# Three adaLN groups accumulated on VectorE, and a router that reads the unscaled residual

## The diff under test

Groups 4, 8 and 9 leave TensorE's unit-by-unit products. For each of their units VectorE multiplies the 128x2048 weights by a column's conditioning value and adds them to an accumulator, once for either column (`mix`; ScalarE does one first product, `mixed_first`). TensorE then sums each accumulator over the partitions (`ada_sum`: eight 512-column products a group). Their units are loaded among the mLSTM and MLA weights. Layer 1's mixer now holds groups 4 (on VectorE), 5, 6, 7, and its routing window none; attention keeps group 10, one unit at every second step.

The router multiplies the raw residual by weights scaled with the gain (`router_weights`, `raw_logits`); the sums are scaled by `rstd` in one operation, and the shift's share comes from 16 one-column products (`shift_logits`) added in the unfolding. VectorE scales chunks 0 to 3 ahead of the picks and chunks 4 to 7 behind them; the transposes follow in that order, the counts take 5 products instead of 9, and the normalisation of the picked scores moves behind the first row numbers.

The diff, cut to its core:

```diff
+TURNS = [0, 2, 4, 1, 3, 5]
...
+        in_squares = [[(scratch[:, 0:2048], 0, 2048)], [(scratch[:, 2048:3072], 0, 1024), (view(13512, 1024), 1024, 2048)]]
+        in_keys = [[(view(5568, 2048), 0, 2048)], [(view(7616, 2048), 0, 2048)]]
+        in_latents = [[(hflat[:, 0:2048], 0, 2048)], [(hflat[:, 2048:3072], 0, 1024), (view(0, 1024), 1024, 2048)]]
+        ACC = {4: in_squares, 8: in_keys, 9: in_latents}
+        MIXED = tuple(ACC)
+        BESIDE = {c: (10, (c - 4) // 2) for c in range(4, 20, 2)}
+        COLUMNS_BESIDE = {21: 10}
...
+        def mixed_units(g, *rows):
+
+            for k in rows:
+                mixed_unit[g, k] = len(units)
+                add((A["w_ada"][g // 3, k * P:(k + 1) * P, (g % 3) * UNIT:(g % 3 + 1) * UNIT], 1, UNIT), UNIT,
+                    (acc_mixed, mixed_done[g, max(k, 1)]))
...
-        ADA_MIXER = [(), (4, 5, 6), (8, 9, 10), ()]
-        ADA_WINDOW = [(3,), (7,), (11,), ()]
+        ADA_MIXER = [(), (5, 6, 7), (10,), ()]
+        ADA_WINDOW = [(3,), (), (11,), ()]
...
                 for i in range(4):
                     add((w[:, i * 256:(i + 1) * 256], KC, 256), 2048, (qk_full, 2 * (i + 1)))
+                    if i:
+                        mixed_units(4, *((0, 1), (2, 3), (4, 5))[i - 1])
                 for i in range(4):
                     add((w[:, 1024 + i * 256:1024 + (i + 1) * 256], KC, 256), 2048, (v_full, NT * (i + 1)))
+                    if i == 0:
+                        mixed_units(4, 6, 7)
...
                 for i in range(3):
                     add((w[:, i * 256:(i + 1) * 256], KC, 256), 2048, (pl_full, NT * (i + 1)))
+                    mixed_units(8, *((0, 1), (2, 3, 4), (5, 6, 7))[i])
                 for i in range(4):
                     add((A["w_mla_qb"][j][:, i * 384:(i + 1) * 384], QL // P, 384), 1536, (qp_full, i + 1))
+                    mixed_units(9, 2 * i, 2 * i + 1)
...
+            def ada_sum(g):
+
+                pe.wait_ge(mrow_ready, g)
+                pe.wait_ge(mod_added, g)
+                pe.wait_ge(acc_mixed, mixed_done[g, KC - 1])
+                for c in range(2):
+                    for q in range(4):
+                        ap, a = [(ap, a) for ap, a, b in ACC[g][c] if a <= q * 512 < b][0]
+                        ins = mm(ps[7][32 * q:32 * q + 2, :], order[:, 4 - c:6 - c], ap[:, q * 512 - a:(q + 1) * 512 - a],
+                                 c == 0, c == 1)
+                ins.then_inc(ada_unit, KC)
...
+            def raw_logits(L, n, a, b):
+                pe.wait_ge(wra_ready, L + 1)
+                for k in range(a, b):
+                    pe.wait_ge(x_ready, 8 * n + k + 1)
+                    q = k % 4
+                    ins = mm(ps[5][32 * q:32 * q + 32, 0:TOK], w_ra[:, k, :, :].rearrange("p c e -> p (c e)"), xT[:, k, :],
+                             k < 4, k >= 4)
+                    if k >= 4:
+                        ins.then_inc(lg_full, 1)
+
+            def shift_logits(L, bank):
+                pe.wait_ge(mod_added, 3 * L + 2)
+                for c in range(2):
+                    for k in range(KC):
+                        ins = mm(bank[0:1, c * NE:(c + 1) * NE], mod[:, L, 24 + k, c:c + 1], w_rt[:, k, :], k == 0, k == KC - 1)
+                ins.then_inc(sr_full, 1)
+
+            def norm_routed(L, n):
+                if L == 0:
+                    norm(n)
+                    ada(2, 6, 7)
+                    ada_columns(2)
+                    shift_logits(0, ps[5])
+                    raw_logits(L, n, 0, KC)
+                else:
+                    for a, b in ((0, 2), (2, 4), (4, 6), (6, 7), (7, 8)):
+                        raw_logits(L, n, a, b)
+                        norm_squares(n, a, b)
+                    norm_mean(n)
+                pe.wait_ge(sr_ready, L + 1)
+                for t in range(NT):
+                    c = min(t, 1)
+                    mm(ps[4][:, t * NE:(t + 1) * NE], ones[0:1, :], shift_row[:, c * NE:(c + 1) * NE], t == 0, False)
+                pe.wait_ge(lg_ready, L + 1 + (L > 0))
+                for t in range(NT):
+                    c = min(t, 1)
+                    ins = mm(ps[4][:, t * NE:(t + 1) * NE], lg[:, t * P:(t + 1) * P], fold[:, c * NE:(c + 1) * NE], False, t == NT - 1)
+                ins.then_inc(rt_full, 1)
...
             def experts(L, n):
-                side(ps[6], w_rt, n)
-                for c in range(2 * NT):
-                    if c == 2:
-                        unfold(ps[6], L + 1 + (L > 0), rt_full)
+                def count_picks():
+                    pe.wait_ge(mask_ready, L + 1)
+                    pick = rt[:, 5, :]
+                    sums = ps[6][:, 64:64 + (NT + 1) * NE]
+                    mm(sums[:, NE:], ones[:, :], pick, True, False)
+                    mm(sums[:, 0:NE], tri[:, 0:P], pick[:, 0:NE], False, False)
+                    mm(sums[:, NE:NT * NE], tri[:, 0:P], pick[:, NE:], False, False)
+                    mm(sums[:, 2 * NE:], ones[:, :], pick[:, 0:2 * NE], False, False)
+                    mm(sums[:, NT * NE:], ones[:, :], pick[:, 0:NE], False, True).then_inc(pos_full, 1)
+
+                for c in TURNS:
+                    if c == 1:
+                        count_picks()
+                    pe.wait_ge(h_ready, 16 * n + (8 if c % 2 == 0 else 16))
+                    if c == 4:
+                        pe.wait_ge(rt_e, L + 1)
                     for k in range(4):
                         ins = pe.transpose(ps[c][:, k * P:(k + 1) * P],
                                            hT[:, 4 * (c % 2) + k, (c // 2) * P:(c // 2 + 1) * P], ident[:, :])
                     ins.then_inc(ht_full, 1)
 
                 for g in ADA_WINDOW[L]:
-                    ada(g, 4, 5)
-                pe.wait_ge(mask_ready, L + 1)
-                pick = rt[:, 5, :]
-                for t in range(NT + 1):
-                    for q in range(min(t, NT - 1) + 1):
-                        ins = mm(ps[6][:, 64 + t * NE:64 + (t + 1) * NE], tri[:, 0:P] if q == t else ones[:, :],
-                                 pick[:, q * NE:(q + 1) * NE], q == 0, q == min(t, NT - 1))
-                ins.then_inc(pos_full, 1)
-                for g in ADA_WINDOW[L]:
-                    ada(g, 6)
+                    ada(g, 4, 5, 6)
...
+            def mixed_first(g):
+
+                i = MIXED.index(g)
+                arrived(act, mixed_unit[g, 0])
+                for ap, a, b in ACC[g][0]:
+                    ins = act.activation(ap, slot(mixed_unit[g, 0])[:, a:b], ACT.Copy, scale=cond[:, 0, 0:1])
+                ins.then_inc(acc_set, 1)
...
+                bias = mod[:, L, 24:32, :]
+                shift_chunks(n, bias, 0, 2)
                 act.wait_ge(rt_full, L + 1)
-                act.activation(rt[:, 1, :], ps[6][:, 0:48], ACT.Exp, scale=-1.0).then_inc(rt_e, 1)
-                for c in range(2 * NT):
-                    act.wait_ge(ht_full, 2 * NT * L + c + 1)
-                    act.activation(htok[:, c // 2, :].rearrange("p (k q) -> p k q", k=KC)[:, :, (c % 2) * 64:(c % 2 + 1) * 64],
-                                   ps[c][:, :].rearrange("p (q k) -> p k q", k=KC), ACT.Copy).then_inc(ht_ready, 1)
...
+            def mix(g, *rows):
+
+                i = MIXED.index(g)
+                for k in rows:
+                    w = slot(mixed_unit[g, k])
+                    arrived(v, mixed_unit[g, k])
+                    for c in (1, 0):
+                        if c == 0 and k == 0:
+                            continue
+                        if c == 0 and k == 1:
+                            v.wait_ge(acc_set, i + 1)
+                        if c == 1 and k:
+                            v.wait_ge(acc_mixed, mixed_done[g, k - 1] - (len(ACC[g][0]) if k > 1 else 0))
+                        if c == 0 and k > 1:
+                            v.wait_ge(acc_mixed, mixed_done[g, k - 1])
+                        for ap, a, b in ACC[g][c]:
+                            if k:
+                                ins = v.scalar_tensor_tensor(out=ap, in0=w[:, a:b], scalar=cond[:, k, c:c + 1], in1=ap,
+                                                             op0=ALU.mult, op1=ALU.add)
+                            else:
+                                ins = v.tensor_scalar(ap, w[:, a:b], cond[:, k, c:c + 1], None, ALU.mult)
+                            ins.then_inc(acc_mixed, 1)
+
+            def scale_input(gain, lo, hi):
+                for k in range(lo, hi):
+                    for c in range(2):
+                        a, b = SPAN[c]
+                        v.scalar_tensor_tensor(out=hT[:, k, a:b], in0=xT[:, k, a:b], scalar=gain[:, k, c:c + 1], in1=rstd[:, a:b],
+                                               op0=ALU.mult, op1=ALU.mult).then_inc(h_scaled, 1)
...
+            def shift_copy(L, bank):
+                v.wait_ge(sr_full, L + 1)
+                v.tensor_copy(shift_row, bank[0:1, 0:2 * NE]).then_inc(sr_ready, 1)
+
+            def router_weights(L):
```

(147 more changed lines are left out.)

77 lines of the change are left out of this document (41 added, 36 removed).

## The program it belongs to

```python
def ada_mod(cvec, w, b):                       # once per layer, for c and for c_ctx
    m = jax.nn.silu(cvec) @ w + b              # w: 1024 x 6144
    return m.reshape(cvec.shape[0], 6, D_MODEL)

def modulate(h, shift, scale):
    return h * (1.0 + scale[:, None, :]) + shift[:, None, :]

for i in range(4):                             # mixers: pool, mLSTM, MLA, pool
    mod = ada_mod(c, w_ada[i], b_ada[i])
    h = modulate(rmsnorm(x, norm_mix[i]), mod[:, 0], mod[:, 1])
    x = x + mod[:, None, 2] * mixer(h)
    h = modulate(rmsnorm(x, norm_ffn[i]), mod[:, 3], mod[:, 4])
    x = x + mod[:, None, 5] * moe(h, w_router, b_router, wg[i], wu[i], wd[i])

def moe(x, ...):                               # 16 experts in 4 groups of 4
    scores = sigmoid(x @ w_router)
    sel = scores + b_router
    # the best group by the sum of its two best sel; in it the two best experts;
    # their scores, divided by their sum, weight silu(x @ wg) * (x @ wu) @ wd
```

## Baseline

| | before |
|---|---|
| median of three runs (lowest to highest) | 1325.13 us (1319.93 to 1325.91) |
| profiled execution | 1324.39 us, span 1322.7 us |
| TensorE busy | 1200.5 us, 91% of the span |
| VectorE busy | 383.4 us, 29% |
| ScalarE busy | 316.7 us, 24% |
| DMA | 389.57 MB, mean 295 GB/s |
| chain that ended last | TensorE 76%, DMA 10%, VectorE 5%, SyncE's queue 3%, issue 3%, ScalarE 2% |

### Its profile

The page is one execution under the profiler, slowest core; times in us unless marked ns, Lnnn a source line. Parts: engine busy times, 40 slices in busy tenths (PEclk is TensorE's granted clock), DMA queues, the critical chain, the costliest instruction groups (busy, mean ns, idle before and its releaser), DMA issues.

```text
span 1322.7 us, 24788 instructions
## 1 busy us (share of the span) xinstructions
PE 1200.5 (91%) x10404; PEld 697.5 (53%) x10404; DVE 383.4 (29%) x1218; ACT 316.7 (24%) x716; POOL 122.6 (9%) x188
## 2 busy tenths in 40 slices
PE   4788998789998899899978999999999997789996
PEld 2446544447885554654447643445465444565544
DVE  1345111340004522621132023341451115561113
ACT  1240111231124522211133211230411114401113
POOL 2000100210000000111020000000002111001101
PEclk9898999889999999899989999999999998989998
DMA  9999999794326873898979223891689987658993
GB/s 349 412 421 421 409 413 421 282 350 151 119 96 247 298 314 140 321 409 347 412 271 351 69 96 106 357 363 64 251 344 357 419 359 277 273 214 355 397 390 136
DMA packets 89708, 389.57 MB, mean 295 GB/s; under 512 B 10456, under 2 KB 38604, under 8 KB 53240
## 3 DMA queue, kind: packets, MB, share of 16 engines
q1 hardware_dynamic: 71568, 336.61, 65.2%
q0 software_dynamic: 17456, 51.07, 10.5%
q10 hardware_dynamic: 568, 0.23, 0.1%
HBM read 370.96 MB, written 27.96 MB: 302 GB/s over the span
## 4 chain that ended last, share of the span: by engine, by line
PE 76%; DMA 10%; DVE 5%; SPq 3%; issue 3%; ACT 2%; POOL 1%; POOLq 0%; DVEq 0%; ACTq 0%
PE bank L491 70%; DMA sb_ring<-in_w_ada 3%; PE bank L966 3%; SPq L449 2%; DMA slot_out<-sb_arena,sb_homes 2%; DMA sb_arena<-slot_out,sb_slots 2%; DMA sb_ring<-in_w_exp_up 2%; POOL sb_arena L2132 1%; DVE sb_xT L1994 1%; PE bank L984 1%; DMA slot_out<-sb_arena 1%; DMA sb_arena<-token_rows,sb_rows 1%; PE bank L894 0%; DVE sb_arena L1954 0%; PE bank L1017 0%
## 5 line engine op out<-in xcount | busy, mean ns | idle before, releaser
L491 PE MATMUL bank<-sb_ring,sb_arena 128*32 128x256 f32 (+1 forms) x6112 | 449.9, 429 | 17.3 <-DMA sb_ring<-in_w_exp_down 8.0
L491 PEld LDWEIGHTS bank<-sb_ring,sb_arena 128*32 128x32 f32 x6112 | 212.5, 111 | 197.8 <-issue 108.0
L491 PE MATMUL bank<-sb_arena 128*128 128x128 f32 (+11 forms) x776 | 140.7, 361 | 10.9 <-DVE sb_arena L1840 7.0
L491 PE MATMUL bank<-sb_ring,sb_hT 128*128 128x256 f32 x624 | 140.8, 387 | 6.2 <-ACT sb_hT L1225 6.2
L491 PEld LDWEIGHTS bank<-sb_ring,sb_hT 128*128 128x128 f32 x624 | 120.6, 194 | 26.9 <-issue 9.1
L491 PEld LDWEIGHTS bank<-sb_arena 128*128 128x128 f32 (+2 forms) x776 | 102.7, 194 | 45.6 <-issue 13.0
L491 PE MATMUL bank<-sb_ring,sb_cond 128*2 128x512 f32 x768 | 94.9, 616 | 8.8 <-DMA sb_ring<-in_w_ada 8.5
L491 PE MATMUL bank<-sb_arena,sb_ring 128*128 128x384 f32 (+2 forms) x288 | 95.5, 507 | 3.0 <-DVE sb_arena L1710 2.1
L1941 DVE TENSOR_TENSOR sb_arena<-sb_arena,bank 128x256 f32<-128x256 f32 x40 | 16.8, 421 | 248.9 <-PE bank L491 248.9
L491 PE MATMUL bank<-sb_hT,sb_ring 128*128 128x384 f32 x256 | 85.8, 498 | 2.6 <-ACT sb_hT L1225 2.6
L491 PEld LDWEIGHTS bank<-sb_arena,sb_ring 128*128 128x128 f32 (+1 forms) x288 | 49.9, 181 | 44.9 <-issue 19.0
(11 more groups left out here) (318 smaller groups left out, 1013.8 us busy)
## 6 DMA issues: line engine op xcount, KB each, us to landing
sb_ring<-in_w_ada SPq DMA_DIRECT2D x96, 1024.0 KB, 8.7
sb_ring<-in_w_exp_gate SPq DMA_DIRECT2D x60, 1024.0 KB, 10.4
sb_ring<-in_w_exp_up SPq DMA_DIRECT2D x60, 1024.0 KB, 12.7
sb_ring<-in_w_exp_down SPq DMA_DIRECT2D x60, 1024.0 KB, 15.1
sb_ring<-in_w_mlstm_in SPq DMA_DIRECT2D x12, 1024.0 KB, 12.1
token_rows<-sb_arena POOLq DMA_DIRECT2D x12, 512.0 KB, 7.6
slot_out<-sb_arena POOLq DMA_DIRECT2D x9, 512.0 KB, 8.8
sb_scratch<-in_w_exp_gate SPq DMA_DIRECT2D x4, 1024.0 KB, 9.0
```

The lines of the kernel that those rows point to most:

```text
L491: return pe.matmul(out, lhsT, rhs, start=first, stop=last)
```

## On the chip

The kernel needs nearly the same time, 0.44% less.

The changed kernel takes 1318.85 us (median of 20 runs, 1310.15 to 1325.16) against 1324.47 us (20 runs, 1319.93 to 1328.03). The ratio is 0.9956 with a 95% interval of 0.9941 to 0.9970: 5.6 us came off where 19 were forecast, and the time lies just above the range. The profiled execution took 1321.04 us, with a span of 1319.4 us (before: 1324.39 and 1322.7). TensorE is busy 1189.4 us (before 1200.5), VectorE 484.4 us (before 383.4). The two spans lie 3.3 us apart, so stretches read from these traces add up to 3.3 us and not to the 5.6 of the medians.

What follows compares the result with a forecast made beforehand. TensorE was taken to bound the mixers and mostly wait in the routing. MLA with attention 5, routings of layers 1 to 3 15, layer 0 3, less layer 1's 4: 19 us off 1325, so 1306 us (1293 to 1318).

Steps and rivals of the forecast that it cites:

- layers 1 to 3 gain 5 each, layer 0 3: In the routings: picks start some 5 us earlier, giving 15 us in layers 1 to 3 and 3 in layer 0.
- the pace of its steps: In attention: late steps start 2.7 us apart, so losing groups 8 and 9 (14.4 us) returns only 12 us.
- the sums: In MLA and attention: two sums on TensorE, each as wide as two units, give back 3.6 us.
- VectorE's collisions: In MLA: queries, rotations and value copies queue behind VectorE's added work, 3 us lost.
- VectorE's new work: On VectorE: the moved groups add about 110 us of work.
- 2.4 us for 2048 columns: On VectorE: estimated time of one 2048-column operation, from 0.43 us for 256 columns, fifteen times a group.
- The collisions of 30 us: In MLA: VectorE's two groups push rotations and value copies onto the path, about 1335 us; chance of slower 0.07.
- group 4's sum and columns: In layer 1's mLSTM mixer: this added work costs 2.4 us.
- the shift's logits: In layer 1, just ahead of the output projection: 32 small passes at about 0.12 us cost 4 us.
- a net 4: In layer 1: loss left from added work of 2.4 and 4 us, as its window had run mostly in waits.

## Review

### Why the prediction was wrong

It forecast 1306 us (1293 to 1318) and 19 us of gain; 5.6 us came.

**Main cause: in the routings of layers 0 and 2 the tokens' way through memory, not the picks, ended last.** The forecast gave the routings 18 us (5 in each of layers 1 to 3 and 3 in layer 0), because the picks start earlier. They do: 2.96 us after the scaling began instead of 8.88. But in layers 1 and 3 the first one-hot product, which needs the picks and the transposed rows, began only 3.4 us sooner after the mean (17.1 us instead of 20.5), since half of the scaling and of the transposes now stands behind the picks. These two layers, where no adaLN unit loads, gained 7.1 and 5.4 us all the same, in part by luck: 2.3 and 1.9 us came from that product's clock, on which the forecast had not counted, and in layer 1 1.3 from the group that left. Layer 0 lost 4.7 and layer 2 lost 2.2, so the four gave 5.6. By the traces of the two kernels the whole gain is 3.3 us, 15.7 short of the forecast, and the routings lack 12.4 of that. The second round of experts reads tokens that are first written to memory and then gathered. Before, the slot computation lasted longer than the write and hid it; now the write ends last in layers 0 and 2.

- *Layer 0: the split made the write late.* Half of the input is scaled behind the picks, so the last part of the write goes out 22.4 us after the mean instead of 17.1, and it takes 14.90 us beside a DMA that is busy all the time (423 GB/s). The row numbers were ready 1.8 us sooner, the gather started 4.1 us later. With the scaling put back in one piece in layers 0 and 2, layer 0's routing takes 44.90 us instead of 50.16, and the kernel 1312.57 us; even so layer 0 gains 0.6 us on the kernel before and not 3.
- *Layer 2: the ring's loads set the transfers.* Here the scaling in one piece changed little (41.40 against 41.69 us); the write, issued earlier, took 15.79 us instead of 10.41. The row numbers were ready 2.9 us sooner than before. The wait for the write took 1.2 of that back, and the gather, issued into a fuller DMA (389 GB/s against 321), took 10.05 us instead of 7.15; what follows took 0.8 us more. With the adaLN group moved out of this window, the routing took 34.75 us with the split kept, 4.8 less than before: close to the 5 that were forecast.
- *Layer 1 is the counterpart.* With its adaLN group left in the window (and VectorE's three back on TensorE) it took 38.41 us instead of 32.83. That the change emptied this window was worth 5.6 us; the forecast saw next to nothing there, since TensorE only fills its waits with that group. The row numbers came 3.1 us later with the group's products ahead of them, and the gather took 8.29 us instead of 5.04.

The step that failed is "layers 1 to 3 gain 5 each, layer 0 3": it followed VectorE and TensorE and left out the two transfers, although the kernel before had the gather of 9.50 us on its chain in layer 0, and although the forecast itself called layer 0's DMA saturated. In place of 3 and 5 us gained, layers 0 and 2 lost 4.7 and 2.2. In the layers where nothing loads, the earlier picks were worth 3.4 us and not 5.

The ring's loads go through SyncE's queue, the write through GpSimd's. The last 512 KB part of the write landed in 4.9 and 5.7 us in layers 1 and 3, in 14.9 and 10.4 in layers 0 and 2. The Trainium skill, "DMA: Bandwidth & Descriptors", section "Queues, rings and completion order", says that each DMA engine takes turns, packet by packet, between the queues that have work for it. These times fit that; no run here shows the turns themselves.

**Near in sum, off in its terms: MLA and attention.** Attention was to lose 12 us net of the pace of its steps, and the sums and VectorE's collisions were to give back 6.6: about 5 net. Against the kernel with these groups back on TensorE, attention took 71.7 us instead of 80.1, and the way from the first projection to attention 111.7 instead of 109.2: 5.9 us net. So the steps gave 8.4 and not 12, and the way cost 2.5. That the sum came out is luck: in the trace of the changed kernel the granted clock fell for some 14 us at the start of attention. In the kernel with the scaling in one piece in all layers, whose attention is the same code, it stayed at 1.00, and attention took 65.5 us (816.8 to 882.3), 14.6 less than the 80.1. With the scaling in one piece in layers 0 and 2 alone, the same attention took 71.9 us, again at 0.90. The forecast had no term for the clock. VectorE's new work was 102.7 us (forecast 110). Its 2.4 us for 2048 columns does not follow from 0.43 us for 256, which makes 3.4 by proportion, but 2.35 were measured. The collisions of 30 us, named as the strongest way to slower, did not come:

```profile
L1658 DVE SCALAR_TENSOR_TENSOR sb_arena<-sb_ring,sb_cond,sb_arena 128x1024 f32<-128x1024 f32 (+1 forms) x28 | 49.8, 1812 | 0.1
L1658 DVE SCALAR_TENSOR_TENSOR sb_hT<-sb_ring,sb_cond,sb_hT 128x1024 f32<-128x1024 f32 (+1 forms) x14 | 25.2, 1813 | 0.1
L1658 DVE SCALAR_TENSOR_TENSOR sb_scratch<-sb_ring,sb_cond,sb_scratch 128x1024 f32<-128x1024 f32 (+1 forms) x14 | 24.9, 1810 | 0.1
L1661 DVE TENSOR_SCALAR sb_arena<-sb_ring,sb_cond 128x1024 f32<-128x1024 f32 (+1 forms) x3 | 2.8, 917 | 0.0
```

(Groups of VectorE's operations in the changed kernel: count, busy us, mean ns, idle us before them.)

**Near in sum, wrong in a term: the mLSTM.** It was charged 6.4 us (2.4 for group 4's sum and columns, 4 for the shift's logits), which entered the sum as a net 4, and with its norm it took 5.9 more. But the shift's logits took 0.95 us, not 4. Some 1.6 us went in the first head, where the granted clock was 0.50 and four products took 1.92 us instead of 1.03, and about 1 in the norm, where the raw logits' products interleave:

```profile
488.70 0.95 PE L524 MATMUL bank<-sb_w_rt,sb_mod 128*1 128x16 f32 x32 [0.81 <-ACT sb_arena L1393]
...
531.49 0.87 PE L524 MATMUL bank<-sb_xT,sb_w_ra 128*32 128x384 f32 x8
```

The first is the timeline's row of the 32 passes of the shift's logits, 0.03 us each: products of one column do not cost what those of 128 columns do (0.12).

### What to carry to other kernels

When a chain of small operations gets shorter, look for the transfer that ran hidden behind it, and price it at the DMA's load in that very window. A filler that is free for an idle engine is not free if its operands load through queues that the next stage's transfer needs. Reordering that delays a transfer's source pays only where that transfer has slack: here the split brought the first product 0.5 us forward where the DMA was idle and cost 5 us in layer 0 where it was not. Look at the granted clock before a shorter or longer stage is put down to the change: the same attention took 71.7 us in one trace and 65.5 in another.

### What the runs showed of the hardware

The granted clock at the end of a routing differs between runs of the same code. In layer 3 the changed kernel's first 60 one-hot passes took 6.83 us in its trace, and 9.57 in that of the kernel with the scaling whole in layers 0 and 2, whose layer 3 is unchanged. Stretches of the changed kernel, before and in these passes:

```profile
1148.00:1159.00 11.00, 6.93 (x34) 6.03 (x34) 10.31 (x49) 6.74 (x17) 0.61 (x2) 0.66 0.00 0
1159.00:1167.00 8.00, 7.34 (x72) 7.18 (x76) 6.47 (x35) 2.40 (x3) 1.02 (x2) 1.00 0.52 199
```

and of that kernel:

```profile
1138.00:1149.00 11.00, 6.93 (x34) 6.03 (x34) 10.31 (x50) 6.75 (x16) 0.81 (x2) 0.66 0.00 0
1149.00:1160.00 11.00, 10.53 (x80) 10.20 (x84) 6.68 (x36) 2.21 (x3) 0.83 (x2) 0.72 0.38 144
```

TensorE had been equally busy ahead of both (6.93 of 11 us at a mean of 0.66), and the clock then was 1.00 in the one and 0.72 in the other: 2.7 us in one routing. The Trainium skill, "TensorE: Matmul & The Clock Gate", Part 1, has the clock at one of two levels, 1.2 or 2.4 GHz, according to how busy the engine has been. By that the means of 0.66 and 0.72 are mixtures of the two, and the traces agree: the changed kernel's granted clock is 0.50 from 425.2 to 428.5 us and 1.00 from 1159 to 1167. Busy time in the stretch ahead does not tell the two traces apart. Before the change these passes took 8.76 to 9.41 us in all four layers and after it 6.83 to 6.86, so some 2 us of each gain in layers 1 and 3 is clock. Over all six traces, with the scaling ahead of the picks in one piece, they took 8.28 to 9.68 us in all ten routings; with the scaling split 6.83 to 6.86 in eleven of fourteen, and 8.66, 8.77 and 9.57 in the other three. That speaks for the split's later transposes as a help, but no run tests them alone. Why the clock rose in time in one run and not in the other stays open.

Attention shows the same at a greater cost. Its same first steps in the changed kernel, and in the kernel with the scaling whole in all layers:

```profile
824.50:840.50 16.00, 15.96 (x44) 9.22 (x46) 5.82 (x21) 3.47 (x13) 0.00 (x0) 0.57 0.00 0
```

```profile
824.30:834.00 9.70, 9.62 (x43) 5.74 (x43) 5.77 (x22) 3.40 (x13) 0.00 (x0) 1.00 0.00 0
```

The same work took 16.0 us at a mean clock of 0.57 and 9.7 at 1.00: 6.3 us, more than the change gained. TensorE's work ahead of both was the same, ending in the same wait of 1.43 us for VectorE. What let the clock fall in one and not in the other is not shown.
